# Layer norms without GpSimd, activation tables loaded early, and the first two weight chunks multiplied in step with the normalised tiles

## What was changed

- Layer norm: GpSimd centred tiles 3 to 7 and multiplied the odd tiles by the root; now VectorE centres and multiplies all tiles, two centred before the root is known, each other one just before it is multiplied. The scale and shift of all tiles but the first are applied by ScalarE. The residual's factor SQ is computed after the modulation and no longer before it.
- Tables: ScalarE loads the table set for Ln, or for Silu, at the start of a phase (`preload_act_table_set`); the Silu of the mixer's gate r is moved behind its eviction. The other loads stay automatic.
- First two chunks: in eight places (qm, f0, f10, mix0, f20, f11, mix1, f21) TensorE multiplies each activation tile by both chunks before it goes to the next one. The second chunk is split ahead of the norm, by all three engines.
- Third chunk: it is split on ScalarE before the evictions of the first chunk, and not after those of the second.

The diff, cut to its core (the second-chunk split shown for qm stands in the same form before f0 and f10):

```diff
+        if n + 1 < len(WIDE) and WIDE[n + 1] in SECOND or i in SECOND:
+            return [WIDE[n + 2]]
         out = [i] if n and WIDE[n] - WIDE[n - 1] > 3 else []
-        if n + 1 < len(WIDE) and WIDE[n + 1] - i <= 3:
+        if n + 1 < len(WIDE) and WIDE[n + 1] - i <= 3 and not (n and WIDE[n - 1] in SECOND):
             out.append(WIDE[n + 1])
         return out
+    SECOND = {CH[name][j] for name, j in (("qm", 1), ("f0_gu", 1), ("f10_gu", 1), ("e_lr", 0), ("f20_gu", 1),
+                                          ("f11_gu", 1), ("n_q", 0), ("f21_gu", 1))}
+    AFTER = {"f10": CH["e_lr"][0], "mix0": CH["f20_gu"][1], "f20": CH["f11_gu"][1], "f11": CH["n_q"][0], "mix1": CH["f21_gu"][1],
+             "f21": None}
...
+    def pe_pair(e, of, *chunks):
+        outs = [[ps.take(e, t, *freed) for t, freed in tiles] for _, _, tiles in chunks]
+        n = nk(chunks[0][0])
+        kc = (n + 1) // 2
+        for k in range(n):
+            hi, lo, ready = of[k]
+            for (i, T, tiles), out in zip(chunks, outs):
+                h, l = parts_of(i)
+                if k in (0, kc):
+                    e.wait_ge(*at(("hi", i, int(k >= kc))))
+                    e.wait_ge(*at(("lo", i, int(k >= kc))))
+                if i == chunks[0][0]:
+                    for x in ready:
+                        e.wait_ge(*at(x))
+                for c, (t, _) in enumerate(tiles):
+                    col = slice(P * c, P * c + P)
+                    m = pe_product(e, out[c][:, 0:T], h[:, k, col], l[:, k, col], hi[:, 0:T], lo[:, 0:T], k == 0, k == n - 1)
+                    if k == n - 1:
+                        m.then_inc(*up("tile", ("done", t), *([("end", i)] if c == len(tiles) - 1 else [])))
+                    elif k == kc - 1 and c == len(tiles) - 1:
+                        m.then_inc(*up("half", ("half", i)))
...
+            if h == 0:
+                pe_pair(e, of, *[(CH[name + "_gu"][n], T, gate_tiles(name, n)) for n in range(2)])
+            for j in range(0 if h else 2, HALF):
...
+    def act_half(e, i, q):
+        src, (h, _) = staged(i), parts_of(i)
+        k0, k1 = halves(i)[q]
+        e.wait_ge(*at(("wf", i)))
+        if slot_freed(i, q):
+            e.wait_ge(*at(slot_freed(i, q)))
+        e.copy(h[:, k0:k1, :], src[:, k0:k1, :]).then_inc(*up("w_hi", ("hi", i, q)))
+    def act_logs(e):
+        e.preload_act_table_set("natural_log")
+    def act_silus(e):
+        e.preload_act_table_set("silu_and_others")
     def act_split(e, i):
-        src, (h, _) = staged(i), parts_of(i)
-        e.wait_ge(*at(("wf", i)))
-        for q, (k0, k1) in enumerate(halves(i)):
-            if slot_freed(i, q):
-                e.wait_ge(*at(slot_freed(i, q)))
-            e.copy(h[:, k0:k1, :], src[:, k0:k1, :]).then_inc(*up("w_hi", ("hi", i, q)))
+        for q in range(len(halves(i))):
+            act_half(e, i, q)
...
+            if h:
+                act_logs(e)
...
+    def act_last(e, st, T):
+        i = AFTER[st]
+        if i:
+            act_half(e, i, 0)
+        act_collect(e, st, 7, T)
+        if i and len(halves(i)) > 1:
+            act_half(e, i, 1)
+        act_norm(e, st, T)
     def act_norm(e, st, T):
         t, r = TMP[4][:, 0:T], STAT[0][:, 0:T]
...
         e.activation(r, t, ACT.Ln, bias=eps).then_inc(*up("ln", (st, "ln")))
         e.wait_ge(*at((st, "ln")))
         e.activation(r, r, ACT.Exp, scale=-0.5).then_inc(*up("root", (st, "root")))
-        e.wait_ge(*at((st, "root")))
-        e.mul(SQ[:, 0:T], r, ALPHA).then_inc(*up("mean", (st, "up")))
-    def act_modulate(e, st, l, g, T):
+    def act_modulate(e, st, before, l, g, T):
         e.wait_ge(*at(("mod", l, g)))
         for k in range(KT):
             t = TMP[k % 3]
             for r in range(T // S):
                 c = slice(S * r, S * r + S)
                 up_, sh = MOD[:, l, 8 * (g + 1) + k, r:r + 1], MOD[:, l, 8 * g + k, r:r + 1]
-                e.wait_ge(*at((st, "mt", k, 0 if k % 2 else r)))
-                if k % 2:
+                e.wait_ge(*at((st, "mt", k, 0 if k else r)))
+                if k:
                     e.activation(t[:, c], t[:, c], ACT.Identity, bias=sh, scale=up_).then_inc(*up("mod_t", (st, "mt2", k, r)))
                 else:
                     e.activation(Hh[:, k, c], t[:, c], ACT.Identity, bias=sh).then_inc(
                         *up("h_hi", (st, "mh", k, r), *([(st + "h", k)] if r == T // S - 1 else [])))
-            if k % 2:
+            if k:
                 e.wait_ge(*at((st, "mt2", k, T // S - 1)))
                 e.copy(Hh[:, k, 0:T], t[:, 0:T]).then_inc(*up("h_hi", (st + "h", k)))
+        e.mul(SQ[:, 0:T], STAT[0][:, 0:T], ALPHA).then_inc(*up("mean", (before, "up")))
...
-                e.activation(GR[:, c, :], ps["gr", c], ACT.Silu).then_inc(*up("a_evict", ("gr", c)))
+                act_evict(e, GR[:, c, :], ("gr", c)).then_inc(*up("a_evict", ("gr", c)))
...
+        act_silus(e)
+        for c in range(4):
+            e.wait_ge(*at(("gr", c)))
+            e.activation(GR[:, c, :], GR[:, c, :], ACT.Silu).then_inc(*up("silu", ("grs", c)))
...
+                if j == 7:
+                    act_half(e, CH["qm"][1], 0)
                 act_square(e, HT[j], X[:, j, lat], ("wsq", j), ("wx", j))
+        act_half(e, CH["qm"][1], 1)
...
+    def dve_centre(e, before, k, T):
+        e.wait_ge(*at((before, "xsq", k)))
+        e.tensor_tensor(X[:, k, 0:T], X[:, k, 0:T], SUM[:, 0:T], ALU.subtract).then_inc(*up("x", (before, "x_mu", k)))
     def dve_modulate(e, st, before, l, g, T):
         root = STAT[0]
-        e.wait_ge(*at((before, "root")))
         e.wait_ge(*at(("mod", l, g)))
         for k in range(KT + 1):
-            if k < KT and k % 2 == 0:
+            if k < KT:
                 t = TMP[k % 3]
+                if k > 1:
+                    dve_centre(e, before, k, T)
                 e.wait_ge(*at((before, "x_mu", k)))
                 if k >= 3:
                     e.wait_ge(*at((st + "l", k - 3)))
+                if k:
+                    e.tensor_tensor(t[:, 0:T], X[:, k, 0:T], root[:, 0:T], ALU.mult).then_inc(*up("scaled", (st, "mt", k, 0)))
+                else:
+                    e.wait_ge(*at((before, "root")))
+                    for r in range(T // S):
+                        c = slice(S * r, S * r + S)
+                        e.scalar_tensor_tensor(out=t[:, c], in0=X[:, k, c], scalar=MOD[:, l, 8 * (g + 1) + k, r:r + 1],
+                                               in1=root[:, c], op0=ALU.mult, op1=ALU.mult).then_inc(*up("scaled", (st, "mt", k, r)))
+            if k == 1:
                 for r in range(T // S):
                     c = slice(S * r, S * r + S)
-                    e.scalar_tensor_tensor(out=t[:, c], in0=X[:, k, c], scalar=MOD[:, l, 8 * (g + 1) + k, r:r + 1], in1=root[:, c],
-                                           op0=ALU.mult, op1=ALU.mult).then_inc(*up("scaled", (st, "mt", k, r)))
-            if k:
+                    e.wait_ge(*at((st, "mh", 0, r)))
+                    e.scalar_tensor_tensor(out=Hl[:, 0, c], in0=TMP[0][:, c], scalar=MOD[:, l, 8 * g, r:r + 1],
+                                           in1=Hh[:, 0, c].bitcast(F32), op0=ALU.add, op1=ALU.subtract).then_inc(
+                        *up("h_lo", *([(st + "l", 0)] if r == T // S - 1 else [])))
+            elif k:
                 i = k - 1
-                t = TMP[i % 3]
-                if i % 2:
-                    dve_low(e, Hl[:, i, 0:T], t[:, 0:T], Hh[:, i, 0:T], (st + "h", i), (st + "l", i))
-                else:
-                    for r in range(T // S):
-                        c = slice(S * r, S * r + S)
-                        e.wait_ge(*at((st, "mh", i, r)))
-                        e.scalar_tensor_tensor(out=Hl[:, i, c], in0=t[:, c], scalar=MOD[:, l, 8 * g + i, r:r + 1],
-                                               in1=Hh[:, i, c].bitcast(F32), op0=ALU.add, op1=ALU.subtract).then_inc(
-                            *up("h_lo", *([(st + "l", i)] if r == T // S - 1 else [])))
+                dve_low(e, Hl[:, i, 0:T], TMP[i % 3][:, 0:T], Hh[:, i, 0:T], (st + "h", i), (st + "l", i))
...
+        if AFTER[st]:
+            dve_split(e, AFTER[st])
+        t = TMP[4][:, 0:T]
         e.wait_ge(*at((st, "musq")))
         e.wait_ge(*at((st, "m2")))
-        e.tensor_tensor(TMP[4][:, 0:T], ps[st, "m2"][:, 0:T], TMP[4][:, 0:T], ALU.subtract).then_inc(*up("var", (st, "var")))
+        e.tensor_tensor(t, ps[st, "m2"][:, 0:T], t, ALU.subtract).then_inc(*up("var", (st, "var")))
         e.wait_ge(*at((st, "mu")))
-        for k in range(3):
-            e.wait_ge(*at((st, "xsq", k)))
-            e.tensor_tensor(X[:, k, 0:T], X[:, k, 0:T], SUM[:, 0:T], ALU.subtract).then_inc(*up("x", (st, "x_mu", k)))
+        for k in range(2):
+            dve_centre(e, st, k, T)
...
+            if k > 1:
+                dve_centre(e, "f21", k, S)
...
-    def pool_modulate(e, st, before, T):
-        e.wait_ge(*at((before, "root")))
```

(92 more changed lines are left out.)

3 lines of the change are left out of this document (1 added, 2 removed).

## The program it belongs to

```python
def layer_norm(x):
    xf = x.astype(jnp.float32)
    mu = jnp.mean(xf, axis=-1, keepdims=True)
    var = jnp.mean(jnp.square(xf - mu), axis=-1, keepdims=True)
    return ((xf - mu) * lax.rsqrt(var + EPS)).astype(x.dtype)

def modulate(x, shift, scale):
    return x * (1.0 + scale) + shift

def post_norm(x, y):
    return layer_norm(ALPHA * x + y)

def swiglu(h, w_in, w_out):
    gate, up = jnp.split(h @ w_in, 2, axis=-1)
    return (jax.nn.silu(gate) * up) @ w_out
...
h = h + y @ w_out[l]
h = h + memory_cross_attention(rmsnorm(h, g_cross[l]), ...)
h = h + conv_ffn(rmsnorm(h, g_ffn[l]), ...)
...
xl = post_norm(xl, 0.5 * g1 * swiglu(modulate(xl, sh1, sc1), ffn1_w_in[l], ffn1_w_out[l]))
hl, hc = modulate(xl, sh2, sc2), modulate(xc, csh2, csc2)
yc, yl = even_mixer(hc, hl, ...) if l % 2 == 0 else odd_mixer(hc, hl, ...)
xl = post_norm(xl, g2 * yl)
xl = post_norm(xl, 0.5 * g3 * swiglu(modulate(xl, sh3, sc3), ffn2_w_in[l], ffn2_w_out[l]))
```

## The kernel as it stood

| | before |
|---|---|
| time, median of 3 runs | 2434.65 us (2434.09 to 2436.27) |
| time of the profiled execution | 2434.04 us |
| its span in the profile | 2431.5 us |
| TensorE matmul busy | 2267.2 us, 93% |
| VectorE busy | 1470.1 us, 60% |
| ScalarE busy | 977.4 us, 40% |
| GpSimd busy | 819.0 us, 34% |
| mean granted TensorE clock | 0.972 |

### Its profile

One profiled execution on the slowest core, in us unless ns is written; L12 is line 12 of the kernel. 1 busy time (PEld: TensorE's weight loads), 2 busy tenths in 40 slices (PEclk: granted clock), 3 DMA queues, 4 the chain that ended last, 5 costly groups with the idle time before them and its releaser, 6 DMA issues.

```text
span 2431.5 us, 32998 instructions
## 1 busy us (share of the span) xinstructions
PE 2267.2 (93%) x12738; PEld 1924.1 (79%) x12738; DVE 1470.1 (60%) x2100; ACT 977.4 (40%) x1580; POOL 819.0 (34%) x428
## 2 busy tenths in 40 slices
PE   6997989889999988988979999989999989998998
PEld 6976989888888866775758888868888868778997
DVE  3644475757787666655677776478765474346335
ACT  5645445452222235544352223252223244455443
POOL 3323335342222243421243222154222254205544
PEclk9998999999999999998989999999999999998999
DMA  7455435345454321110134443224454262113453
GB/s 265 148 190 203 149 130 181 130 159 204 172 221 189 107 85 70 42 57 18 52 121 145 158 179 131 98 113 175 157 186 169 101 134 92 53 53 122 165 196 108
DMA packets 79544, 329.90 MB, mean 136 GB/s; under 512 B 18928, under 2 KB 29296, under 8 KB 55840
## 3 DMA queue, kind: packets, MB, share of 16 engines
q1 hardware_dynamic: 79392, 327.81, 38.0%
HBM read 326.70 MB, written 1.08 MB: 135 GB/s over the span
## 4 chain that ended last, share of the span: by engine, by line
PE 80%; DVE 9%; ACT 5%; issue 3%; POOL 1%; DMA 0%; SPq 0%; DVEq 0%; POOLq 0%; ACTq 0%
PE ps L556 24%; PE ps L558 24%; PE ps L557 24%; PE ps L654 3%; PE ps L672 2%; DVE TMP L1587 2%; ACT WH L922 2%; PE ps L662 1%; DVE TMP L1634 1%; DVE WL L1391 1%; PE ps L769 1%; ACT L933 1%; DVE X L1696 1%; DMA WF<-in_w 0%; ACT L935 0%
## 5 line engine op out<-in xcount | busy, mean ns | idle before, releaser
L2014 POOL TENSOR_TENSOR WL<-WF,WH 128x1024 fp32r<-128x1024 f32 (+1 forms) x253 | 595.1, 2352 | 1328.2 <-ACT WH L922 1327.5
L556 PE MATMUL ps<-Hh,WH 128*128 128x256 f32 (+1 forms) x2526 | 873.1, 346 | 102.3 <-DVE Hl L1645 46.4
L557 PE MATMUL ps<-Hl,WH 128*128 128x256 f32 (+1 forms) x2526 | 865.5, 343 | 0.0
L558 PE MATMUL ps<-Hh,WL 128*128 128x256 f32 (+1 forms) x2526 | 864.9, 342 | 0.0
L556 PEld LDWEIGHTS ps<-Hh,WH 128*128 128x128 f32 x2526 | 488.9, 194 | 177.0 <-issue 100.1
L922 ACT CAST WH<-WF 128x1024 fp32r<-128x1024 f32 (+1 forms) x508 | 465.2, 955 | 266.6 <-PE ps L558 256.0
L558 PEld LDWEIGHTS ps<-Hh,WL 128*128 128x128 f32 x2526 | 488.4, 193 | 53.1
L557 PEld LDWEIGHTS ps<-Hl,WH 128*128 128x128 f32 x2526 | 489.3, 194 | 51.7 <-issue 0.2
L1471 DVE CUSTOM_DVE_ANT_0 TMP<-AR 128x1024 f32<-128x1024 f32 x216 | 414.1, 1956 | 23.4 <-DMA AR<-in_ada 22.3
L1391 DVE TENSOR_TENSOR WL<-WF,WH 128x1024 fp32r<-128x1024 f32 (+2 forms) x255 | 321.4, 1261 | 121.7 <-ACT WH L922 120.9
L556 PE MATMUL ps<-HIDh,WH 128*128 128x512 f32 (+1 forms) x880 | 307.3, 349 | 4.4 <-DVE WL L1391 3.6
(11 more groups left out here) (203 smaller groups left out, 2114.0 us busy)
## 6 DMA issues: line engine op xcount, KB each, us to landing
WF<-in_w SPq DMA_DIRECT2D x182, 1024.0 KB, 4.8
AR<-in_ada SPq DMA_DIRECT2D x120, 512.0 KB, 5.7
WF<-in_w SPq DMA_DIRECT2D x80, 704.0 KB, 4.1
AR<-bias_rows SPq DMA_DIRECT2D x3, 1024.0 KB, 13.4
AR<-in_rpb SPq DMA_DIRECT2D x12, 256.0 KB, 6.6
AR<-in_cond SPq DMA_DIRECT2D x2, 1024.0 KB, 6.9
X<-in_x SPq DMA_DIRECT2D x2, 512.0 KB, 4.1
X<-in_mem SPq DMA_DIRECT2D x1, 1024.0 KB, 14.8
```

The lines of the kernel that those rows point to most:

```text
L556: e.matmul(out, lh, rh, start=first, stop=False)
L557: e.matmul(out, lh, rl, start=False, stop=False)
L558: return e.matmul(out, ll, rh, start=False, stop=end)
L2014: e.tensor_tensor(l[:, k0:k1, :], src[:, k0:k1, :], h[:, k0:k1, :].bitcast(F32), ALU.subtract).then_inc(*up("p_lo", ("lo", i, 1)))
```

## Forecast, written ahead of the run

At a stage's end the ScalarE and VectorE chain was taken to set the time, TensorE waiting; 23 + 6 + 2 - 4 = 27 us off 2434.65 gave about 2408 us, 8 times in 10 between 2397 and 2421.

## Timing with the edit

About level: a run takes 0.25% less time than it did.

| | before | after |
|---|---|---|
| time, median | 2435.05 us (8 runs) | 2428.80 us (8 runs) |
| ratio to before, 95% interval | | 0.9975 (0.9964 to 0.9985) |
| span of the profiled execution | 2431.5 us | 2425.7 us |
| TensorE matmul busy | 2267.2 us | 2274.9 us |
| VectorE / ScalarE / GpSimd busy | 1470.1 / 977.4 / 819.0 us | 1458.3 / 987.7 / 759.4 us |

The account below looks back on a forecast made before the run.

Parts of the forecast that it names:

- The RMS norms: Norms before qm, f0 and f10: about 2 us gained each from the early table and the pair, 6 us.
- The late splits: Third chunk's second half can only be split once the pair has ended; 4 us lost over eight places.
- The layer norms: Five stage boundaries: 5.1 us saved at each, somewhat less at the last, 23 us in all.
- an earlier first product: At a layer norm: less centring, fewer GpSimd collisions and the early Ln table bring the first product 3.8 us earlier.
- pace: At a layer norm: 1.3 us saved by steadier pacing and less time at a low clock.
- The tables: Table loads elsewhere than at the norms: 2 us gained.
- the Exp load: At a layer norm's root: the Exp table load of 1.28 us was expected to stay.
- The end of the program: Last norm, with VectorE centring alone: even, no gain or loss.
- The rival I named: GpSimd's splits slow VectorE's norm operations to 1.59 us each, boundaries some 4 us longer, near 2455 us; slower given 0.04.

## Looking back

### Why the time fell by 6 us and not by 27

**The main cause.** Read from the starts of TensorE's matmuls, the change gave 20.5 us at the five layer norms and lost 10.0 us in the first block, in f0 and at the start of f10, 3.0 us inside the even mixer and 1.7 us at the end. The greatest loss comes from what was put in front of ScalarE's weight splits at the RMS norms, where two chunks in step had nothing to win: pairs 5.7 us, table loads most of the rest. With the pairs at the RMS norms undone and the table loads written by hand taken out ahead of the first layer norm, the kernel took 2421.82 us against 2428.80 with the whole change, and with the Silu of the mixer's gate r also back in its place 2415.52 us, against some 2435 us before.

**The RMS norms: forecast 6 us won, measured 10.0 us lost. This is the step that failed.** The forecast took the pair and the early table as good at every norm, 2 us each. At the three norms the first product waited 4.25, 4.32 and 5.10 us before and 3.92, 3.93 and 4.70 us after: 1.1 us won in all. The pair had nothing to add. At an RMS norm a tile has 256 columns and comes every 0.73 us, and a chunk needs 6 x 0.12 = 0.72 us for it; in the kernel before, TensorE ran from the first product of f0, at 306.99, to 327.77 without a wait. And the pair has a price. When it ends, two gates are ready at once, and ScalarE works in program order: the fourth chunk's split stood behind one gate, the fifth's behind two more, as the third chunk's turn has no split of its own any more. TensorE waited 0.17, 1.64 and 4.17 us for the third to fifth chunk, where it waited 0.98, 1.00 and 1.02 before. With the pairs at the RMS norms undone alone, the losses up to f0, in f0 and up to f10 fell from 2.6, 3.4 and 4.0 to 0.7, 1.3 and 2.3 us. With the hand-written loads of the first block and f0 gone too, they were -0.9, -0.1 and 1.4 us.

**The late splits: forecast 4 us lost over eight places.** The size is near: waits for GpSimd's part of a split rose from 3.9 to 6.9 us in all. But nearly all of it came at one place, the odd mixer, where the third chunk was waited for 3.00 us and before 0.55. What the pairs did to the fourth and fifth chunk was not in the forecast.

**The layer norms: forecast 23 us, measured 20.5 us.** The forecast put 3.8 us per norm on an earlier first product and 1.3 us on pace. The start is nearly as forecast: the five waits fell by 17.5 us, at the end of f10 from 10.26 to 6.05 us. But this gain is kept only with the pair and the early split of the second chunk. With the new norm and neither pairs nor table loads by hand the kernel took 2438.15 us, no faster than before, and the five norms summed to 0.1 us of loss; with the loads and no pair, and the same 28.9 us of waiting for first products as with pairs, it took 2442.97 us.

One reason is the pace. In the kernel before, where GpSimd made half of the multiplications, two tiles came every 3.24 us, 1.62 us each:

```profile
911.57 0.68 DVE L1401 TENSOR_TENSOR Hl<-TMP,Hh 128x512 fp32r<-128x512 f32 x1
914.81 0.68 DVE L1401 TENSOR_TENSOR Hl<-TMP,Hh 128x512 fp32r<-128x512 f32 x1
```

Now VectorE does three operations of 0.68 us per tile, and one comes every 1.93 us (913.54, 915.47, 917.39), while one chunk of two column tiles needs 6 x 0.227 = 1.36 us of TensorE at the high clock. Without pairs this gave 13 waits of some 0.3 us, 3.7 us in all. The larger reason is the second chunk's weights. Their split stands behind the norm in the order of ScalarE and VectorE, so it comes later when the norm's later tiles do: without any pair TensorE waited 5.01 us for it before f20, where it had waited 2.64 in the kernel before, and 49.3 us for VectorE's part of the splits in all, against 33.5 with the whole change. The third is the clock: without pairs and loads TensorE was busy for 11.5 us longer than before with the same matmuls, 99 us of it at the low clock and not 82. With pairs, the second chunk is split ahead of the norm, and two chunks give TensorE up to 12 x 0.227 = 2.7 us of work per tile, so no later tile is waited for. The runs undo the pair and the early split together; which of the two is worth more is not shown by a run of its own.

**The tables: forecast 2 us won elsewhere, and the Exp load to stay.** The Exp load stayed, 1.28 us at each root. But loads were moved and hardly saved: ScalarE's loads fell from 53 to 51. One put early is free only where ScalarE has time. At a layer norm it has: the first product waited 6.05 us with it and 6.78 without, the 0.7 us of the forecast, and from f20 to f11 the kernel with loads won 3.8 us, without them 1.8 us. In f0 it stands in front of a weight split (times of the kernel with the whole change):

```profile
499.69 0.41 ACT L1116 CAST HIDh<-TMP 128x256 fp32r<-128x256 f32 x1 [0.49 <-DVE TMP L1678]
500.11 1.28 ACT L964 ACT_TABLE_LOAD   x1
501.40 1.46 ACT L961 CAST WH<-WF 128x768 fp32r<-128x768 f32 x2
```

and TensorE's next product waited 2.15 us, to 503.37, and not 0.74 as before; from 504.64 on its matmuls ran 0.21 us apart and no longer 0.12. A second hand-written load, at the start of f10, cost 1.4 us in the kernels that had no pair there. Without the loads the stretch from f0 to f10 lost 1.5 us and not 4.0. The Trainium skill, "ScalarE: Activation LUTs", section "What ACT_TABLE_LOAD costs", puts a switch of the table set at a load of about 1283 ns plus a drain of about 1380 ns. The load agrees with the trace to the nanosecond, but the drain does not show: the load starts 0.02 us after the Ln ahead of it has ended (907.94), and the next activation starts 1.29 us after the load has started (907.96 to 909.25).

**The even mixer: not in the forecast at all.** The diff moves the four Silus of r behind the v chunks. There a load of 1.28 us and 2.19 us of Silus come between the last eviction and the high parts that the product with uq waits for. TensorE waits 2.79 us for that product. The loss was 2.9 us even with neither pairs nor loads by hand, and with the Silu put back the stage was 0.3 us faster than before.

**The end of the program: forecast even, measured 1.7 us lost.** With nothing left of the change but the new norm, it was 2.2 us. Behind the last matmul the tiles used to be centred by VectorE and GpSimd while the root was made, and VectorE then took 3.12 us for eight multiplications. Now six of the eight centrings come after the root as well, and centring and multiplying last from 2416.74 to 2422.26, 5.5 us; the load for Ln that is gone from there gives back 1.28 us.

**The rival I named, splits on GpSimd that hold up VectorE in the norm,** came only in a small form: at three of the norms the first centring took 1.43 us beside the end of a split, but VectorE still had to wait for the root behind it (0.88 us at 1976.76), and all other centrings and multiplications of full tiles took 0.64 to 0.69 us. The forecast's price for it did not add up either: 4.8 us per tile over eight tiles, against 1.62 us before, would be far more than 4 us a norm. In f0 the hold-up does show, as it did before the change: a VectorE operation that takes 0.41 us at its shortest took 2.32 us beside a GpSimd split of 2.40 us that had started 0.23 us ahead of it, and ended 0.15 us after it. "SBUF — State Buffer" of the Trainium skill, section "SBUF: two separate sides", says that the port pair that the two share is an exclusive lock, which the one that starts first holds for its whole instruction; these two rows agree with it.

**What stays open.** Stages with the same program differ by up to 3.4 us from trace to trace, with the same idle time of TensorE and a lower granted clock in the slower one (0.85 against 0.98 over the same matmuls from f11 to mix1). The runs of the kernel with the RMS pairs undone spread over 11 us in the same way, from 0.974 at 2420 to 2424 us to 0.969 at 2429 to 2431 us. Why the clock falls at such a place in one kernel and not in another is not shown. Whether another order of the splits would have saved the pair at f0 was not tried, nor the kernel that took 2415.52 us without its hand-written load at the start of f10, which costs 1.4 us there. The small rise of some 0.5 us in f21 was not looked into.

### What to carry to other kernels

An earlier start of a product is worth only what comes after it leaves: compare the time to make a tile with the time to multiply it, and ask when the next weights will be ready; where making is slower, have a second chunk of weights ready and give the multiplier more work per tile. Where the two are equal, doing two chunks in step only brings the consumers of both at once and delays what stands behind them in an engine that works in program order. A table load or an operation that is "moved off the path" lands on another: look at what stands behind it in its new place and who waits for that.

### What the runs showed of the hardware that was not expected

- A wait can cost twice. After the wait of 4.17 us at f0 the granted clock was 0.51; us, then busy time by engine, clock and DMA share, in the kernel after:

```profile
340.70:343.90 3.20, 3.19 (x15) 3.20 (x16) 3.13 (x3) 0.00 (x0) 2.09 (x1) 0.51 0.08 10
508.00:514.00 6.00, 6.00 (x52) 6.00 (x51) 1.81 (x3) 2.19 (x5) 2.46 (x2) 1.00 0.35 125
```

In the first stretch TensorE made 15 matmuls in 3.2 us (0.21 us each, near 1.2 GHz), in the second 52 in 6.0 us (0.115 us, 2.4 GHz). It need not be so: after a wait of 2.15 us in the kernel with the RMS pairs undone, at 501.41, the clock stayed at 1.00.

- Two engines were no faster at centring than one. Before, GpSimd's five tiles took 7.68 us and VectorE's three 4.77 us beside them; now VectorE's eight take 0.64 to 0.69 us each, some 5.4 us in all (where no split of GpSimd falls on them).
